# Experts ranked by token count on the chip: five on 128 gathered slots, three on all tokens

### What is the reference?

```python
def _moe_swiglu(h, router_w, router_b, w_in, w_out):
    probs = jax.nn.softmax((h @ router_w + router_b).astype(jnp.float32), axis=-1)
    top_p, top_i = lax.top_k(probs, TOP_K)                       # TOP_K = 2
    top_p = top_p / jnp.sum(top_p, axis=-1, keepdims=True)
    combine = jnp.sum(jax.nn.one_hot(top_i, N_EXPERTS) * top_p[..., None], axis=-2)
    gate, up = jnp.split(jnp.einsum('bld,edf->blef', h, w_in), 2, axis=-1)
    act = jax.nn.silu(gate) * up * combine[..., None]
    return jnp.einsum('blef,efd->bld', act, w_out)
# h: 256 x 1024; w_in: 8 x 1024 x 2816 (gate and up, 1408 each); w_out: 8 x 1408 x 1024
```

### What does the change do?

The router also counts the tokens of each expert (matrix products of the top-2 mask with ones and with a strict triangle, which gives each token's place within its expert). VectorE ranks the experts by count; the ranks' expert numbers (IDS) are read by SyncE, which fills them into the addresses of the weight transfers. Ranks 0 to 2 run as before, on all 256 tokens. Ranks 3 to 7 run on 128 slots: one-hot matrices PICK gather the tokens through TensorE, gate and up now have the gathered tokens stationary and the weights moving, 512, 512 and 384 wide, the hidden values are turned by TensorE, and the result, scaled by the combine weight, is scattered back through the turned one-hot (BACK). Ranks run in the order 0, 1, 3, 4, 5, 6, 7, 2. Many semaphores of other stages are merged into shared ones.

```diff
+WIDE = 3
+SMALL = NE - WIDE
+ORDER = [0, 1, 3, 4, 5, 6, 7, 2]
+CHUNKS = [512, 512, 384]
...
+            for q, e in enumerate(ORDER):
...
+                if wide(e):
+                    for i in range(6):
+                        sched.append(("pair", l, i, e))
+                        if q == 0:
+                            sched.append(("prep", l, i))
...
+                extra = {m: [] for m in range(18)}
+                extra[1] += [("silu", e, 0)] + ([] if wide(before) else [("scatter", before)])
+                extra[3].append(("hid", e, 0))
+                extra[5].append(("silu", e, 1))
+                extra[7].append(("hid", e, 1))
+                extra[9] += [("silu", e, 2), ("turnh", e, 0)]
+                extra[10].append(("turnh", e, 1))
+                extra[11].append(("hid", e, 2))
+                extra[12].append(("turnh", e, 2))
+                if not wide(after):
+                    extra[14].append(("gather", after, 0))
+                    extra[16].append(("gather", after, 1))
+                extra[17].append(("scaled", e))
+                for m in range(18):
+                    sched += [("stile", l, m, e)] + extra[m]
...
+                if n == moe_first:
+                    sp.wait_ge(ev("route_dve"), 3)
+                if moe(n) and (n == moe_first or tiles[n][3] != tiles[n - 1][3]):
+                    expert = sp.value_load(IDS[0:1, tiles[n][3]:tiles[n][3] + 1], min_val=0, max_val=NE - 1)
+                sp.dma_start(tile_view(WRING, n % RING, n), tile_source(n, expert if moe(n) else None))\
...
+            def gather(e, part):
...
+                src = (HKH, HKL)[part]
+                for kb in range(KB):
+                    for g in range(G):
+                        last = mm(PS[:, kb // 4, (kb % 4) * P:(kb % 4 + 1) * P], src[:, g, kb * P:(kb + 1) * P], PICK[:, g, j, :],
+                                  start=g == 0, stop=g == 1)
...
+            def stile(l, m, e):
...
+                for half in range(2):
+                    pe.wait_ge(hi_ready, 4 * split_no[n] + 2 * half + 2)
+                    pe.wait_ge(lo_ready, 4 * split_no[n] + 2 * half + 2)
...
+                            kb = 4 * (i % 2) + 2 * half + x
+                            first, end = kb == 0, kb == KB - 1
+                            hi, lo, out = XGH[:, kb, :], XGL[:, kb, :], PS[:, (0, 2, 0)[i // 2] + (kind == "su"), 0:w]
+                            wh, wl = h[:, x, :], s[:, x, :]
+                        mm(out, hi, wh, start=first, stop=False)
+                        mm(out, hi, wl, start=False, stop=False)
+                        last = mm(out, lo, wh, start=False, stop=end)
+                    last.then_inc(tile_done if half else ev("half_done"), 1)
...
+            def scatter(e):
...
+                for g in range(G):
+                    for src in (OH_, OL_):
+                        for c in range(2):
+                            last = mm(PS[:, 4 + 2 * g + c, :], BACK[:, j, g * T:(g + 1) * T], src[:, c * 512:(c + 1) * 512],
+                                      start=False, stop=False, skip_group_check=True)
...
-                if m >= 2:
-                    prev = next(q for q in range(n - 1, -1, -1) if split(q) and split_no[q] == m - 2)
-                    act.wait_ge(tile_done, prev + 1)
-                k, w = tile_width(n)
-                for c in (slice(0, k * w // 2), slice(k * w // 2, k * w)):
-                    fn(WH[:, m % 2, c], WRING[:, n % RING, c], ACT.Copy).then_inc(hi_ready, 2)
+                for half in range(2):
+                    if m >= 2:
+                        slot_free(act, n, half)
+                    fn(half_view(WH, m % 2, n, half), half_view(WRING, n % RING, n, half), ACT.Copy).then_inc(hi_ready, 2)
```

More of the change, by code:

```diff
@@ L19 @@
 F32R = mybir.dt.float32r
+I32 = mybir.dt.int32
 U8 = mybir.dt.uint8
@@ L203, in schedule @@
             sched += [("router", l)]
-            for e in range(NE):
-                sched += [("pair", l, i, e) for i in range(6)] + [("down", l, e)]
+            for q, e in enumerate(ORDER):
+                before = ORDER[q - 1] if q else 0
+                after = ORDER[q + 1] if q + 1 < NE else 0
+                if wide(e):
[3 more added lines that the diff above has]
+                            sched.append(("prep", l, i))
+                        elif i == 0 and not wide(before):
+                            sched.append(("scatter", before))
+                    for i in range(6):
+                        sched.append(("xdown", l, i, e))
+                        if i in (2, 4) and not wide(after):
+                            sched.append(("gather", after, i // 2 - 1))
+                    continue
+                extra = {m: [] for m in range(18)}
[13 more added lines that the diff above has]
+                    sched += [("stile", l, m, e)] + extra[m]
         sched += norm(l, 1, (l + 1, 0) if l + 1 < LAYERS else None)
@@ L220, in schedule @@
         elif what == "down":
-            tiles += [("down", a[0], i, a[1]) for i in range(11 if a[0] % 2 == 0 else 6)]
+            tiles += [("down", a[0], i, a[1]) for i in range(11)]
+        elif what == "xdown":
+            tiles.append(("down", *a))
+        elif what == "stile":
+            l, m, e = a
+            tiles.append((("sg", "su")[m // 2 % 2], l, m // 4 * 2 + m % 2, e) if m < 12 else ("sd", l, m - 12, e))
     return sched, tiles
@@ L440, in tile_width, with half_view, tile_source @@
                 return (4, 512)
-            if kind == "down" and l % 2 == 1 and i == 5:
+            if kind in ("sg", "su"):
+                return (4, CHUNKS[i // 2])
+            if kind in ("down", "sd") and l % 2 == 1 and i == 5:
                 return (1, D)
             return (2, D)
+        def half_view(tensor, slot, n, half):
+            kind, l, i, e = tiles[n]
+            k, w = tile_width(n)
+            if kind in ("sg", "su"):
+                return tensor[:, slot, half * 1024:half * 1024 + 1024].rearrange("p (k w) -> p k w", k=2)[:, :, 0:w]
+            if kind == "sd":
+                return tensor[:, slot, half * 1024:half * 1024 + k * w // 2]
+            return tensor[:, slot, half * (k * w // 2):(half + 1) * (k * w // 2)]
         def tile_view(tensor, slot, n):
             k, w = tile_width(n)
+            if tiles[n][0] in ("sg", "su"):
+                return tensor[:, slot, :].rearrange("p (k w) -> p k w", k=4)[:, :, 0:w]
+            if tiles[n][0] == "sd" and k == 1:
+                return tensor[:, slot, :].rearrange("p (k w) -> p k w", k=2)[:, :, 0:512]
             return tensor[:, slot, 0:k * w].rearrange("p (k w) -> p k w", k=k)
-        def tile_source(n):
+        def tile_source(n, expert=None):
             kind, l, i, e = tiles[n]
@@ L511, in behind_norm, with moe, small_tile, slot_before @@
             l, w = divmod(i, 2)
-            return number[("o", l, 3, 0) if w == 0 else ("down", l, 10 if l % 2 == 0 else 5, 0 if l % 2 == 0 else NE - 1)] + 2
+            return number[("o", l, 3, 0) if w == 0 else ("down", l, 10 if l % 2 == 0 else 5, 0 if l % 2 == 0 else ORDER[-1])] + 2
+        def moe(n):
+            return tiles[n][0] in ("sg", "su", "sd") or tiles[n][0] in ("gate", "up", "down") and tiles[n][1] % 2 == 1
+        moe_first = next(n for n in range(NT) if moe(n))
+        small_tiles = [n for n in range(NT) if tiles[n][0] in ("sg", "su", "sd")]
+        small_no = {n: q for q, n in enumerate(small_tiles)}
+        def small_tile(e, m):
+            return small_tiles[18 * (e - WIDE) + m]
+        def slot_before(n):
+            return next(q for q in range(n - 1, -1, -1) if split(q) and split_no[q] == split_no[n] - 2)
+        def slot_free(engine, n, half):
+            old = slot_before(n)
+            if old in small_no and half == 0:
+                engine.wait_ge(ev("half_done"), small_no[old] + 1)
+            else:
+                engine.wait_ge(tile_done, old + 1)
+        flat = lambda x: x.rearrange("p a t -> p (a t)")
         act_read = sem("act_read")
@@ new lines, in stile @@
+            def stile(l, m, e):
+                n, j = small_tile(e, m), e - WIDE
+                kind, _, i, _ = tiles[n]
+                k, w = tile_width(n)
+                if m == 0:
+                    pe.wait_ge(ev("gather_act"), 2 * j + 2)
+                    pe.wait_ge(ev("gather_dve"), 2 * j + 2)
+                elif m == 4 and j:
+                    pe.wait_ge(ev("scaled_lo"), j)
+                elif m == 8:
+                    pe.wait_ge(ev("silu_small"), 3 * j + 1)
+                elif m == 10:
+                    pe.wait_ge(ev("hidden_small"), 3 * j + 1)
+                elif m == 12:
+                    pe.wait_ge(ev("turned_lo"), 3 * j + 2)
+                elif m == 16:
+                    pe.wait_ge(ev("turned_lo"), 3 * j + 3)
+                for half in range(2):
+                    pe.wait_ge(hi_ready, 4 * split_no[n] + 2 * half + 2)
+                    pe.wait_ge(lo_ready, 4 * split_no[n] + 2 * half + 2)
```

(105 more changed lines are left out.)

335 lines of the change are left out of this document (245 added, 90 removed).

### Where does the old version spend its time?

How to read it: one execution, slowest core, us unless ns; L and a number is a source line. 1 busy time by engine, 2 the same in 40 slices (tenths; PEclk the granted TensorE clock), 3 DMA queues, 4 the chain that set the end, 5 groups by cost and what they waited for, 6 DMA issues and landing times.

```text
span 2121.5 us, 31242 instructions
## 1 busy us (share of the span) xinstructions
PE 1867.4 (88%) x13109; PEld 1665.3 (78%) x13109; DVE 1143.2 (54%) x1619; ACT 764.6 (36%) x1092; POOL 127.7 (6%) x176
## 2 busy tenths in 40 slices
PE   3789898888799978889988887899999999999996
PEld 1767787657699866777867676889898999989895
DVE  0646655476654465554444766455454555555454
ACT  1333333332444344222232323344343434444342
POOL 3011101010100000110010100000000000000000
PEclk9979999899899988886787997999999999999998
DMA  9413443613555532133332223355656555655551
GB/s 315 127 40 120 156 146 121 194 61 102 160 179 180 197 105 89 61 100 100 99 102 86 75 100 119 110 185 173 199 170 190 186 180 171 187 180 178 190 177 70
DMA packets 247420, 301.29 MB, mean 142 GB/s; under 512 B 8427, under 2 KB 224080, under 8 KB 247152
## 3 DMA queue, kind: packets, MB, share of 16 engines
q1 hardware_dynamic: 240112, 286.28, 42.2%
q0 software_dynamic: 4192, 11.28, 1.8%
q10 hardware_dynamic: 2976, 1.73, 0.3%
HBM read 297.69 MB, written 1.57 MB: 141 GB/s over the span
## 4 chain that ended last, share of the span: by engine, by line
PE 73%; DVE 9%; ACT 5%; issue 2%; DMA 0%; ACTq 0%; DVEq 0%
PE PS L718 13%; PE PS L720 13%; PE PS L719 12%; PE PS L1053 6%; PE PS L1055 5%; PE PS L1054 5%; PE PS L831 2%; PE PS L878 2%; PE PS L881 2%; PE PS L899 1%; DVE WL L1445 1%; ACT WH L1165 1%; PE PS L894 1%; PE PS L755 1%; PE PS L1067 1%
## 5 line engine op out<-in xcount | busy, mean ns | idle before, releaser
L718 PE MATMUL PS<-HTH,WH 128*128 128x256 f32 x2448 | 721.2, 295 | 26.2 <-DVE HTL L1524 9.0
L1445 DVE TENSOR_TENSOR WL<-WRING,WH 128x1024 fp32r<-128x1024 f32 (+1 forms) x426 | 475.2, 1157 | 479.4 <-ACT WH L1165 475.7
L720 PE MATMUL PS<-HTH,WL 128*128 128x256 f32 x2448 | 704.0, 288 | 0.0
L719 PE MATMUL PS<-HTL,WH 128*128 128x256 f32 x2448 | 701.7, 287 | 0.0
L1165 ACT ACTIVATE WH<-WRING 128x1024 fp32r<-128x1024 f32 (+1 forms) x426 | 405.4, 999 | 734.4 <-PE PS L720 464.6
L718 PEld LDWEIGHTS PS<-HTH,WH 128*128 128x128 f32 x2448 | 475.3, 194 | 44.3 <-issue 31.4
L719 PEld LDWEIGHTS PS<-HTL,WH 128*128 128x128 f32 x2448 | 477.4, 195 | 1.2 <-issue 0.5
L720 PEld LDWEIGHTS PS<-HTH,WL 128*128 128x128 f32 x2448 | 473.7, 194 | 0.0
L1053 PE MATMUL PS<-WH,AH 128*128 128x512 f32 x440 | 171.9, 391 | 7.3 <-DVE WL L1445 7.3
L1055 PE MATMUL PS<-WL,AH 128*128 128x512 f32 x440 | 171.3, 389 | 0.0
L1054 PE MATMUL PS<-WH,AL 128*128 128x512 f32 x440 | 171.2, 389 | 0.0
(11 more groups left out here) (320 smaller groups left out, 2184.2 us busy)
## 6 DMA issues: line engine op xcount, KB each, us to landing
WRING<-in_exp_w_in SPq DMA_DIRECT2D x80, 1024.0 KB, 5.4
WRING<-in_w_ada SPq DMA_DIRECT2D x48, 1024.0 KB, 5.7
WRING<-in_w_in SPq DMA_DIRECT2D x42, 1024.0 KB, 5.8
WRING<-in_exp_w_out SPq DMA_DIRECT2D x40, 1024.0 KB, 4.9
WRING<-in_ffn_w_in SPq DMA_DIRECT2D x22, 1024.0 KB, 5.1
WRING<-in_ffn_w_out SPq DMA_DIRECT2D x11, 1024.0 KB, 5.0
WRING<-in_w_o SPq DMA_DIRECT2D x8, 1024.0 KB, 5.0
WRING<-in_exp_w_in SPq DMA_DIRECT2D x16, 512.0 KB, 3.9
```

Source lines behind the costliest of these rows:

```text
L718: mm(out, h[:, kb, c], hi[:, kb, :], start=kb == 0, stop=False)
L719: mm(out, h[:, kb, c], lo[:, kb, :], start=False, stop=False)
L720: last = mm(out, s[:, kb, c], hi[:, kb, :], start=False, stop=kb == k - 1)
L1445: tt(WL[:, m % 2, c], WRING[:, n % RING, c], WH[:, m % 2, c].bitcast(F32), ALU.subtract).then_inc(lo_ready, 2)
```

### What were the times without the change?

| what | before |
|---|---|
| time, median of 3 runs | 2123.0 us (2114.79 to 2123.44) |
| the profiled execution: its time, its span | 2123.37 us, 2121.5 us |
| mean granted TensorE clock | 0.923 |
| TensorE, VectorE, ScalarE busy, whole span | 88%, 54%, 36% |
| 1345 to 2080 us (experts): TensorE, VectorE, ScalarE busy | 720.54, 384.49, 300.52 of 735 us |
| DMA in that stretch | 182 GB/s, busy share 0.57 |
| share of TensorE in the chain that ended last | 73% |

### Faster or slower?

The kernel now needs 7.5% less time.

The kernel took 1962.8 us (median of 4 runs, 1959.85 to 1966.69) against 2123.22 us, a ratio of 0.9253 with a 95% interval of 0.9222 to 0.9284. The profiled execution took 1966.69 us, its span is 1964.9 us.

A forecast was written before the change was run, and what follows sets the result against it. The prediction took TensorE to bound the expert stage, 720.5 of 735 us busy. It summed 2123 - 185 (five small experts) + 28 (routing) = 1966 and forecast 1968 us, between 1935 and 2020.

The forecast's parts named there:

- 37 each, 185: Five small experts: at 58 us in place of 95 each saves 37 us, 185 us in all.
- A larger expert costs 95 us: Expert stage: eight experts from 1319.5 us to about 2080, TensorE the limit; the three larger ones keep 95 us each.
- A small expert costs 58 us: Small experts: limits near 50 us behind a ring of three tiles and two split buffers won't overlap fully; 58 us taken.
- three limits near 50 us: Per small expert: TensorE some 50 us, 17.3 MB of weights at 348 GB/s 50 us, VectorE about 47 us.
- TensorE needs some 50 us: Small expert: gate and up products 29 us, down products 14, gather, turning and scatter about 7.
- 47 forecast: VectorE in a small expert: 33 half subtractions at 1.22 us take 40 us, with the new copies about 47.
- TensorE idles 20 us: Before the first expert's product: addresses wait for ranks to about 1329, then first transfer and split; 20 us idle.
- Turning the tokens, the masks and the switches: Added on the path: turning tokens, one-hot masks and switches between experts cost 8 us more.
- Nothing before the router: Ahead of the router: the sum 2123 - 185 + 28 has no term for a change there.
- The other side: Ring passes only 182 GB/s, small experts stay at 95 us, routing's 28 us are loss: 2151 us; slower had chance 0.04.
- 185 and 28: Whole kernel: 185 us saved by five small experts, 28 us added by routing (20 idle, 8 more).

### Why was the prediction right?

Forecast was 1968 us, 1935 to 2020; measured were 1962.8. The main cause of the gain is the five smaller experts on 128 slots: with the ranking kept and all eight experts on all tokens the kernel took 2145.1 us, so the five are worth 182.3 us, 36.5 each. The prediction had 37 each, 185. In the traces an expert fell from 95.7 us to 57.9, 189 us for five.

- *A larger expert costs 95 us, TensorE-bound.* Confirmed: in the kernel before the experts' first products follow each other every 95.7 us (1429.5, 1525.2, 1620.9 and so on), and from the first down product to the end of the experts it took 700.1 us with TensorE busy 98%; the ranked kernel with all experts on all tokens took 700.0. The way to the 95 had luck in it: the stage ends at 2098 us and was read as ending at 2080, and its first expert takes 109.9 us, so that 778.8 us over eight are 97.3. The two slips cancelled.
- *A small expert costs 58 us, as three limits near 50 us do not overlap behind a ring of three.* From the first one's first product to the next larger expert's the five took 289.7 us, 57.9 each. The 58 was taken and not worked out, so its closeness is luck, but the reason held. From gather to gather, in the mean of four, a small expert took 60.0 us (the first of the four holds the end of a larger expert); with a fourth ring buffer 54.6 us, the kernel 1938.8; with half the bytes in the ring of three 54.6 us, 1937.2; with a third of the products left out still 57.7 us, 1955.5. The next transfer into a slot is issued once the subtraction has read it. Landing (5.2 us in the median) and the split behind it (1.05 and twice 1.22) make some 8.7 us for a slot, as an estimate. The products of three tiles take as long: an expert has 18 tiles and some 52 us of products (98% of the 53.7 us below), and 3 x 52 / 18 are 8.7. So every wait on the way is paid.
- *TensorE needs some 50 us for it.* A little too small: with a fourth ring buffer a small expert takes 53.7 us with TensorE busy 98% (54.6 with the stretch that holds the end of the larger expert). A product of 512 columns starts every 0.227 us and not every 0.217, in the kernel before as well: in the 10 us from 1405 on 44 start, and the 46 that the window counts take in two that only reach into it. VectorE was sized well, 47 forecast and 223.2 / 5 = 44.6 measured.
- *TensorE idles 20 us while the addresses wait for the ranks, then transfer and split.* The size is right, the first expert product came 31.4 us after the router's first and not 11.3, and this chain did end last. It is not the only one. With addresses known ahead and the first tiles split early the first product still came after 25.8 us: TensorE's own counting and spreading of the combine weights stand in its queue ahead of it and end only 5.5 us before the tile is ready. So this step failed in part: it followed one chain, where two end close together, and shortening one gives back the difference only. Nor does TensorE idle all of it, 6.2 of the 20 us from 1330 on are products.
- *Turning the tokens, the masks and the switches cost 8 us more.* Too small, and set off by something that was not forecast. Turning and masks took 6.6 us of TensorE within the first expert. The second and the last larger expert, with the gather and the scatter of the small ones beside them, took 98.2 and 97.8 us where the kernel before took 95.7 and 94.5, 5.8 more. But the kernel before also stood, behind its first pair of products, 4.6 us for the turning and spreading of its combine weights and 5.9 us for the pair's read-out; both were gone from there. So up to the first down product the kernel lost 14.2 us and not 20. Moving the counting back to that place, with known addresses, brought the first product 14.5 us forward and the first down product only 1.2.
- *Nothing before the router.* The profiled execution reached the router 10.7 us later than the one of before, and those of the six kernels of the experiments, which are the same up to there but for the early splits of two, 3.3 to 11.5 us later. The cause is open. The granted clock between about 900 and 1100 us does not follow it: 0.78 in the kernel before, 0.76 in the kernel after, 0.78 and 0.76 in two that came 3.3 and 3.4 us later, 0.79 in one that came 11.1 us later. Whether the shared semaphores have a part in it was not tried, and executions of one kernel differ by as much (2114.8 to 2125.2 us before).
- *The other side: a ring that passes no more than 182 GB/s, and 2151 us.* It did not come: over the five small experts the DMA moved 298 GB/s, with a fourth buffer 325.

Added up from the traces, five small experts give 189 us back and everything else costs 32 (20.1 to the first product, 5.8 beside the small experts, 10.7 ahead of the router, less 4.3 in the first expert); forecast were 185 and 28. That the difference of the two profiled spans, 156.6 us, is met to 1 us is luck: two errors of 4 us cancel in it.

The Trainium skill's page "TensorE: Matmul & The Clock Gate", section "Back-to-back issue gap", gives about 131 ns for a sustained product of 512 columns and N / 2.4 + 2.5 = 216 ns for an isolated one. The trace is near the second figure and some 5% above it: in the kernel after 28 products in a row start from 1542.79 to 1549.14 us, 227 ns apart at a granted clock of 1.00. By the first figure such products would have cost 131 / 227 = 0.58 of that, as an estimate from the page; the measurement decides.

### What carries over to other kernels?

When a change takes work from the engine that sets the pace, work out what each of the others needs for the same piece, and then how deep the buffers between them are: here a fourth buffer in a ring of three was worth another 24 us (1962.8 to 1938.8). When two chains end close together ahead of a wait, price both, since shortening one gives back only the difference. And give every term of a sum a stretch in the trace where it can be found afterwards: a total within 6 us of the forecast held one chain that was overlooked, one saving and one cost that nobody had forecast. The three and five themselves hold for any input: 256 tokens with two experts each make 512 places, so the fourth largest count is at most 128.

### What did the runs show of the hardware?

A transfer has a part that does not shrink with its bytes. The page of the kernel after lists the transfers with their size and the median us from issue to landing:

```profile
WRING<-in_exp_w_in SPq DMA_DIRECT2D x70, 1024.0 KB, 5.4
...
WRING<-in_exp_w_in SPq DMA_DIRECT2D x20, 768.0 KB, 4.6
```

In the kernel that loads half of every small tile the page has this row:

```profile
WRING<-in_exp_w_in SPq DMA_DIRECT2D x46, 512.0 KB, 3.7
```

A quarter less takes 0.8 us less and a half 1.7 us less, which would leave 5.4 - 4 x 0.8 = 2.2 us or 5.4 - 2 x 1.7 = 2.0 us for none, as an estimate from these three rows, whose transfers had others in flight beside them. The Trainium skill's page "SBUF — State Buffer", section "The DMA setup-cost knee", states a fixed cost of roughly 2 us a transfer; the trace agrees.

The pace of products that each have a weight load of their own was 0.120 us for 256 columns (in the kernel before, from 1385 us on), 0.174 for 384 (with four ring buffers, from 1632) and 0.227 for 512, from start to start at a granted clock of 1.00: 0.053 to 0.054 us for 128 columns more, and some 0.013 us that stay, as an estimate from these three.

Where TensorE waited more, its granted clock was lower: over the small experts it was 0.97 with three ring buffers (0.94 in one of the stretches), 0.93 with a third of the products left out, and 1.00 with four buffers or with half the bytes, where TensorE's longest wait for another engine was 1.6 us.
